# Late low halves and the carried state on VectorE, the diagonal squares of V copied by ScalarE

## The chip, the cores and the metric

The kernel runs on the eight cores of one Trainium2 chip. Core c computes the 128 rows of the output that start at row 128c; it gets the rows of x up to its own, shifted to the end of a 1024-row buffer with zero rows in front, so all cores run the same instructions. No core sends anything to another. The time is that of the slowest core in device microseconds (us). Three runs of the kernel before took 380.56, 387.34 and 402.2 us; their median is 387.34.

## The reference, cut to what matters

One hybrid block on x of 1024 rows by 1024 channels, all in fp32. The matrix products are computed as three products of a rounded high half and a low half each, which is why low halves exist at all.

```python
h = rms_norm(x, norm_w)
proj = h @ W_in                      # qA kA vA zA qB kB vB zB a b gate
yA = diff_attention(qA, kA, vA) * silu(zA)          # 4 heads, two softmaxes each
q, k, v = short_conv(qB, kB, vB)     # width 4, silu; then l2 norm of q, k
# per chunk: solve (I + A) u = beta v, (I + A) w = beta k exp(g)
#            v_new = u - w S ;  o = q_dec S + a_intra v_new
#            S = S * exp(g_last) + k_tail^T v_new
yB = rms_norm(o) * silu(zB)
m = sigmoid(gate_A) * (yA @ W_upA) + sigmoid(gate_B) * (yB @ W_upB)
out = x + m @ W_out
```

## The kernel before, in words

Each engine has its own queue and works through it in order; semaphores join the queues. TensorE's queue is a stream of "jobs" in the order of `ORDER` (projections of k, v, q, z and the gates, transposes, attention, the up projections, the output), into which the steps of the delta rule (gated DeltaNet) are put at fixed places. Those places, and the order of every step on the other engines, come from the table `AT`: for each kind of step a list of numbers on one scale, a tenth of a TensorE slot each. Each engine sorts its own steps by these numbers and runs them in that order, whatever the data does. So the table sets the order, and waits on semaphores set the times.

**Weights and late slabs.** Weights come from HBM in slabs of 128x512. A split slab is rounded by ScalarE into a high half (type fp32r), and the low half is the slab minus its high half. Up to gate 2 the split slabs lie in small rings (`w_raw`, `w_hi`, `w_lo`). The last 56 split slabs are "late": gates 2, 3, 0 and 1 (8 each), the up projection of the delta rule (`upB`, 8) and the output (16). They lie in rings of 16 in `w_late`, `w_late_hi`, `w_late_lo`. ScalarE makes all 56 late high halves (L868). Of the late low halves GpSimd makes the even ones (L762, 28) and VectorE the odd ones (L1991, 28). TensorE waits for a slab's low half before it starts on the slab (L1413 gates, L1502 `upB`, L1718 and L1719 output).

**The delta rule.** The 1024 rows are 8 tiles of 128. For each pair of tiles the inverse V of a triangular matrix is built: 16x16 blocks by columns on VectorE, then 32x32 blocks (`V32` and its transpose `X32`, both in `VX32`), then 64 and 128 by corner products. The 32x32 blocks have to stand on the diagonal of V, which is 8 matrices (two tiles, four heads) of 128x128, with zeros around them: `place_V` on GpSimd (L789) writes all of V, 128x1024, as `V32` spread four times and multiplied by `quad_of`, a mask of ones and zeros. ScalarE then copies in the corners (L1058, L1063). The same for X is done by ScalarE with two copies of 32 partitions each (L1050).

**The state.** After tile t the state S (four heads, 128x128 each) is the old state times exp(g_last) plus a product in PSUM. GpSimd makes the first factor, `Sg` (`carry`, L795), and VectorE adds PSUM to it (`carried`, L2194). TensorE then multiplies k by S (L1597), VectorE forms the right side `r_in` (L2087, four instructions of 128x128), TensorE solves (L1605), ScalarE takes `v_new` (L1032), TensorE makes the next product (L1611). Six of these updates have a carried factor (t = 1 to 6); the first is a copy (L2196).

**The end.** Per head of the attention: scores (L1695), maxima with the mask (L1959) and their negation (L1962) on VectorE, exponentials on ScalarE (L1219), the combination `prob_c` (L1975) on VectorE, transposes on TensorE (L1454), their copy by ScalarE (L1194), the product with v (L1462). Then the merging of the two branches (L2029, L2036), its transposes (L1712), the high and low halves of them (L1229, L2041), and the output: 16 slabs by three products (L1718, L1719, L1723).

GpSimd also takes the small powers (L826, L830, L833, L837), two other low halves (L810, L813) and the first eight low halves of the kernel (L756).

Of the kernel before, what the change touches and what calls it, by code (L numbers as in the profile page):

```python
# [73 lines left out]
class Job:  # L74
# [43 lines left out]
    "ACT tap0": [949, 1033, 1141, 1189, 2229, 2268, 2454, 2724, 3275, 3648, 3682, 3708, 4168, 4214, 4315, 4474, 7748, 7770, 7866,
        7899],
    "ACT tanh": [1083, 1310, 1683, 1893, 2431, 2579, 2884, 3005, 3839, 3920, 4033, 4138, 4601, 4631, 4948, 4992, 7777, 7958, 7959,  # L120
        7976],
# [24 lines left out]
    "ACT late_hi": [8611, 8634, 8731, 9021, 9209, 9233, 9250, 9257, 9275, 9290, 9369, 9505, 9643, 9645, 9648, 9656, 9681, 9807,  # L146
        9829, 9863, 9885, 9908, 9971, 10100, 10122, 10194, 10217, 10222, 10224, 10227, 10229, 10249, 10271, 10302, 10348, 10583,
        10767, 10800, 10866, 10888, 11071, 11148, 11187, 11211, 11236, 11260, 11307, 11488, 11511, 11566, 11589, 11612, 11635,
        11658, 11682, 11705],
# [34 lines left out]
    "DVE tap": [981, 1015, 1049, 1078, 1112, 1169, 1224, 1304, 1649, 1687, 1825, 1859, 2250, 2271, 2299, 2321, 2328, 2545, 2679,  # L184
        2728, 2809, 2838, 2892, 2947, 3312, 3742, 3831, 3838, 3869, 3886, 3950, 3986, 4010, 4032, 4066, 4100, 4183, 4197, 4240,
        4269, 4325, 4347, 4355, 4374, 4649, 4733, 4799, 4914, 7752, 7755, 7770, 7778, 7835, 7874, 7885, 7894, 7910, 7921, 7951,
        7960],
    "DVE silu": [1140, 1768, 1797, 1940, 2651, 2756, 3034, 3149, 3982, 3994, 4039, 4170, 4704, 4868, 4977, 5031, 7891, 7971, 7983,
        7994],
# [2078 lines left out]
```

## Time and profile before

| | |
|---|---|
| median of three runs | 387.34 us (380.56 to 402.2) |
| the profiled execution | 383.32 us |
| its span on the slowest core (core 3) | 381.5 us |
| spans of the eight cores | 374.3 to 381.5 us |
| TensorE busy | 364.9 us, 96% |
| VectorE busy | 270.3 us, 71% |
| ScalarE busy | 231.3 us, 61% |
| GpSimd busy | 105.0 us, 28% |
| HBM | 49.61 MB read, 131 GB/s over the span |

The busy time of an engine is the time in which at least one of its instructions is running; matmuls overlap, so a busy TensorE is not always at its peak pace. A line such as L1991 is a line of the kernel before, and a group is all instructions of a line that touch the same tiles. A wait is idle time of an engine directly before an instruction, put down to the instruction that ended it. "PEclk" is the clock granted to TensorE, as a share of full speed.

### The profile page before, as it was taken

The page shows a single profiled execution, that of the slowest core. Times are in us where ns is not written, and L with a number is a line of the kernel's source. Part 1 is how long each engine was busy: PE and PEld are TensorE (multiplying, and loading weights), DVE is VectorE, ACT ScalarE, POOL GpSimd, SP SyncE. Part 2 cuts the span into 40 slices and gives each one's busy share as a digit, 9 for nine tenths or more (in the row PEclk, how much of TensorE's full clock was granted, in tenths as well). Part 3 has the DMA queues.
Part 4 walks back from the last instruction along what each step waited for, and adds up shares of the span by engine and source line. Part 5 has one row for each costly group of instructions (what it writes and reads, how often), then busy time and mean ns, then how long its engine had stood idle before and what let it go on. Part 6 is the DMA issues. An engine that isn't in the chain of part 4 may idle for free.

```text
span 381.5 us, 7385 instructions; the slowest of 8 cores (374.3 to 381.5 us)
## 1 busy us (share of the span) xinstructions
PE 364.9 (96%) x2688; PEld 288.9 (76%) x2688; DVE 270.3 (71%) x690; ACT 231.3 (61%) x528; POOL 105.0 (28%) x91
## 2 busy tenths in 40 slices
PE   0899999999999999999999999999999999999986
PEld 0687668777787778888788888789888757778655
DVE  2668789569999797899844953733845268978785
ACT  2777663666856695766676252345834576996560
POOL 2554000030000216103410302440023273564652
PEclk9999999999999999999958999999999999999999
DMA  7966253732435033226513413407795358667771
GB/s 202 270 189 135 67 82 80 146 62 75 118 80 129 10 82 78 68 57 138 167 32 83 107 34 83 112 12 211 180 262 193 96 194 270 214 213 229 232 263 55
DMA packets 27307, 50.62 MB, mean 133 GB/s; under 512 B 3760, under 2 KB 4232, under 8 KB 27272
## 3 DMA queue, kind: packets, MB, share of 16 engines
q1 hardware_dynamic: 26056, 48.04, 45.8%
q10 hardware_dynamic: 1216, 2.12, 3.0%
q8 instruction: 21, 0.34, 0.4%
q14 instruction: 14, 0.11, 0.1%
HBM read 49.61 MB, written 0.54 MB: 131 GB/s over the span
## 4 chain that ended last, share of the span: by engine, by line
PE 81%; DVE 8%; DMA 4%; ACT 2%; SPq 2%; issue 2%; ACTq 0%; DVEq 0%
PE PS L1354 8%; PE PS L1358 8%; PE PS L1356 8%; PE PS L1413 6%; PE PS L1338 4%; PE PS L1336 4%; PE PS L1334 4%; DMA kv<-in_x 4%; PE PS L1403 3%; PE PS L1695 2%; PE PS L1378 2%; PE PS L1597 2%; PE PS L1390 2%; PE PS L1605 2%; PE PS L1462 2%; PE PS L1419 2%
## 5 line engine op out<-in xcount | busy, mean ns | idle before, releaser
L860 ACT ACTIVATE w_hi<-w_raw 128x512 fp32r<-128x512 f32 x62 | 38.5, 628 | 26.6 <-PE PS L1358 22.9
L1985 DVE TENSOR_TENSOR w_lo<-w_raw,w_hi 128x512 fp32r<-128x512 f32 x56 | 38.0, 685 | 17.6 <-ACT w_hi L860 17.5
L762 POOL TENSOR_TENSOR w_late_lo<-w_late,w_late_hi 128x512 fp32r<-128x512 f32 x28 | 38.4, 1393 | 30.5 <-ACT w_late_hi L868 30.5
L1354 PE MATMUL PS<-w_hi,h_hi 128*128 128x512 f32 x112 | 44.9, 401 | 0.0
L1358 PE MATMUL PS<-w_hi,h_lo 128*128 128x512 f32 x112 | 44.9, 401 | 0.0
L1356 PE MATMUL PS<-w_lo,h_hi 128*128 128x512 f32 x112 | 44.6, 398 | 0.0
L837 POOL TENSOR_TENSOR s_r<-s_ss,neg_half 128x8 f32<-128x8 f32 x9 | 17.0, 1884 | 80.7 <-DVE s_ss L1931 80.6
L1848 DVE SCALAR_TENSOR_TENSOR kv<-pre,half_conv,kv 128x512 f32<-128x512 f32 x48 | 35.2, 746 | 3.5 <-ACT kv L964 3.1
L868 ACT ACTIVATE w_late_hi<-w_late 128x512 fp32r<-128x512 f32 x56 | 31.7, 628 | 0.1
L1334 PE MATMUL PS<-h_hi,w_hi 128*128 128x512 f32 x76 | 30.4, 400 | 0.4 <-DVE w_lo L1985 0.4
L1338 PE MATMUL PS<-h_hi,w_lo 128*128 128x512 f32 x76 | 30.7, 404 | 0.0
L1336 PE MATMUL PS<-h_lo,w_hi 128*128 128x512 f32 x76 | 30.1, 396 | 0.0
L1991 DVE TENSOR_TENSOR w_late_lo<-w_late,w_late_hi 128x512 fp32r<-128x512 f32 x28 | 26.0, 955 | 5.6 <-ACT w_late_hi L868 5.6
L1354 PEld LDWEIGHTS PS<-w_hi,h_hi 128*128 128x128 f32 x112 | 21.4, 191 | 4.8 <-issue 0.8
L1356 PEld LDWEIGHTS PS<-w_lo,h_hi 128*128 128x128 f32 x112 | 21.3, 190 | 4.2
L1358 PEld LDWEIGHTS PS<-w_hi,h_lo 128*128 128x128 f32 x112 | 21.2, 189 | 4.1
L789 POOL TENSOR_TENSOR V<-VX,quad_of 128x1024 f32<-128x1024 f32 x4 | 8.3, 2087 | 42.2 <-DVE VX L2182 42.2
L1336 PE MATMUL PS<-h_lo,w_early 128*128 128x512 f32 x48 | 19.6, 407 | 0.0
L1334 PE MATMUL PS<-h_hi,w_early 128*128 128x512 f32 x48 | 19.4, 405 | 0.0
L1338 PE MATMUL PS<-h_hi,w_early 128*128 128x512 f32 x48 | 19.0, 395 | 0.0
L1263 PE MATMUL PS<-ident,kv 128*128 128x128 f32 x64 | 11.4, 332 | 6.5 <-DVE kv L1774 5.7
L1334 PEld LDWEIGHTS PS<-h_hi,w_hi 128*128 128x128 f32 x76 | 14.3, 188 | 3.5 <-DVE w_lo L1985 0.8
(321 smaller groups left out, 906.1 us busy)
## 6 DMA issues: line engine op xcount, KB each, us to landing
w_raw<-in_w_in SPq DMA_DIRECT2D x92, 256.0 KB, 3.6
w_late<-in_w_in SPq DMA_DIRECT2D x18, 512.0 KB, 5.0
kv<-in_x SPq DMA_DIRECT2D x8, 512.0 KB, 9.4
w_late<-in_w_out SPq DMA_DIRECT2D x8, 512.0 KB, 5.3
grow<-g_dram ACTq DMA_DIRECT2D x8, 256.0 KB, 3.7
w_late<-in_w_up_gdn SPq DMA_DIRECT2D x4, 512.0 KB, 5.7
w_late<-in_w_up_da SPq DMA_DIRECT2D x4, 512.0 KB, 5.3
key_mask<-in_mask SPq DMA_DIRECT2D x1, 512.0 KB, 5.2
```

What stands on the lines that cost most here:

```text
L762: pool.tensor_tensor(late_lo(s), place, late_hi(m).bitcast(F32), ALU.subtract).then_inc(late_lo_ready.sem, 1)
L860: act.activation(hi, place, ACT.Copy).then_inc(w_hi_ready.sem, 1)
L868: act.activation(late_hi(m), place, ACT.Copy).then_inc(late_hi_ready.sem, 1)
L1334: pe.matmul(bank, hi[:, cols], h_hi[:, k, toks], start=k == 0, stop=False)
L1336: pe.matmul(bank, hi[:, cols], h_lo[:, k, toks], start=False, stop=False)
L1338: mm = pe.matmul(bank, lo[:, cols], h_hi[:, k, toks], start=False, stop=k == NK - 1)
L1354: pe.matmul(bank, h_hi[:, k, toks], hi, start=k == 0, stop=False)
L1356: pe.matmul(bank, h_hi[:, k, toks], lo, start=False, stop=False)
L1358: mm = pe.matmul(bank, h_lo[:, k, toks], hi, start=False, stop=k == NK - 1)
L1848: dve.scalar_tensor_tensor(out=dst, in0=window(tap), scalar=half_conv[:, channel, tap:tap + 1], in1=dst, op0=ALU.mult, op1=ALU.add).then_i ...
L1985: dve.tensor_tensor(lo, slab_place(s)[0], hi.bitcast(F32), ALU.subtract).then_inc(w_lo_ready.sem, 1)
L1991: dve.tensor_tensor(late_lo(s), slab_place(s)[0], late_hi(m).bitcast(F32), ALU.subtract).then_inc(late_lo_dve_ready.sem, 1)
```

## The change

All 56 late low halves are made by VectorE; the 28 that GpSimd made take their old numbers with them into VectorE's table, and the two semaphores of the late low halves become one. The product `Sg` is dropped: `carried` on VectorE now does four instructions of 128x128, one for each head, that multiply S by exp(g_last) and add PSUM at once. `place_V` is moved to ScalarE with its old numbers: V is cleared once by GpSimd, early, and for each pair four copies of 32 partitions put the blocks on the diagonal. `quad_of` and `Sg` are gone.

```diff
-    "POOL Vd": [3893, 4507, 5405, 7422],
-    "POOL carry": [4141, 4441, 5123, 6085, 6790, 7123],
-    "POOL late_lo": [8641, 8761, 9240, 9260, 9298, 9404, 9646, 9672, 9729, 9901, 9954, 10009, 10153, 10223, 10243, 10295, 10493,
-        10545, 10808, 10896, 11102, 11251, 11307, 11373, 11541, 11620, 11688, 11767],
...
-    "DVE late_lo": [8762, 9050, 9247, 9305, 9541, 9567, 9741, 9807, 9838, 10075, 10093, 10128, 10258, 10321, 10403, 10433, 10727,
-        10759, 10829, 10956, 11199, 11319, 11513, 11572, 11651, 11713, 11828, 11873],
+    "DVE late_lo": [8641, 8761, 8762, 9050, 9240, 9247, 9260, 9298, 9305, 9404, 9541, 9567, 9646, 9672, 9729, 9741, 9807, 9838, 9901,
+        9954, 10009, 10075, 10093, 10128, 10153, 10223, 10243, 10258, 10295, 10321, 10403, 10433, 10493, 10545, 10727, 10759, 10808,
+        10829, 10896, 10956, 11102, 11199, 11251, 11307, 11319, 11373, 11513, 11541, 11572, 11620, 11651, 11688, 11713, 11767, 11828,
+        11873],
...
+    "ACT Vd": [3893, 4507, 5405, 7422],
...
-            def split_late_lo(s):
-                m, place = SLABS[s].late, slab_place(s)[0]
-                pool.wait_ge(late_hi_ready.sem, late_hi_ready.at(m))
-                pool.tensor_tensor(late_lo(s), place, late_hi(m).bitcast(F32), ALU.subtract).then_inc(late_lo_ready.sem, 1)
...
             def clear_V():
                 pool.memset(X[:, :, :], 0.0).then_inc(consts_ready.sem, 1)
-            def place_V(p):
-                pool.wait_ge(v32_ready.sem, v32_ready.at(p))
-                if p > 0:
-                    pool.wait_ge(vnew_mm.sem, vnew_mm.at(2 * p - 1))
-                pool.tensor_tensor(V[:, :, :].rearrange("p g (b i) -> p g b i", i=SUB32), V32[:, :, :].unsqueeze(2).broadcast_to([P, PAIR, 4, SUB32]),
-                                   quad_of[:, :].unsqueeze(1).unsqueeze(3).broadcast_to([P, PAIR, 4, SUB32]), ALU.mult).then_inc(v_blocks.sem, 1)
-            def carry(t):
-                pool.wait_ge(egl_ready.sem, egl_ready.at(t))
-                pool.wait_ge(s_ready.sem, s_ready.at(t - 1))
-                pool.tensor_tensor(Sg[:, :, :], S[:, :, :], egl[:, t, :].unsqueeze(2).broadcast_to([P, HEADS, P]), ALU.mult).then_inc(sg_ready.sem, 1)
+                pool.memset(V[:, :, :], 0.0).then_inc(consts_ready.sem, 1)
-                elif what == "Vd":
-                    place_V(arg)
-                elif what == "carry":
-                    carry(arg)
-                elif what == "late_lo":
-                    split_late_lo(arg)
...
+            def place_V(p):
+                act.wait_ge(v32_ready.sem, v32_ready.at(p))
+                if p > 0:
+                    act.wait_ge(vnew_mm.sem, vnew_mm.at(2 * p - 1))
+                else:
+                    act.wait_ge(consts_ready.sem, N_CONSTS + 2)
+                for q in range(4):
+                    r = slice(SUB32 * q, SUB32 * (q + 1))
+                    ins = act.activation(V[r, :, r], V32[r, :, :], ACT.Copy)
+                ins.then_inc(v_blocks.sem, 1)
...
             def late_slab(s):
-                if m % 2:
-                    pe.wait_ge(late_lo_dve_ready.sem, late_lo_dve_ready.at(m // 2))
-                else:
-                    pe.wait_ge(late_lo_ready.sem, late_lo_ready.at(m // 2))
+                pe.wait_ge(late_lo_ready.sem, late_lo_ready.at(m))
...
-                dve.tensor_tensor(late_lo(s), slab_place(s)[0], late_hi(m).bitcast(F32), ALU.subtract).then_inc(late_lo_dve_ready.sem, 1)
+                dve.tensor_tensor(late_lo(s), slab_place(s)[0], late_hi(m).bitcast(F32), ALU.subtract).then_inc(late_lo_ready.sem, 1)
...
-                timed("DVE", "late_lo", LATE_SPLIT_SLABS[1::2]), timed("DVE", "delta_rows", [None]))
+                timed("DVE", "late_lo", LATE_SPLIT_SLABS), timed("DVE", "delta_rows", [None]))
...
             def carried(t):
                 dve.wait_ge(s_mm.sem, s_mm.at(t))
-                    dve.wait_ge(sg_ready.sem, sg_ready.at(t - 1))
-                    dve.tensor_tensor(S[:, :, :], Sg[:, :, :], bank4(B_S), ALU.add).then_inc(s_ready.sem, 1)
+                    dve.wait_ge(egl_ready.sem, egl_ready.at(t))
+                    dve.wait_ge(s_ready.sem, s_ready.at(t - 1))
+                    for h in range(HEADS):
+                        ins = dve.scalar_tensor_tensor(out=S[:, h, :], in0=S[:, h, :], scalar=egl[:, t, h:h + 1], in1=bank4(B_S)[:, h, :],
+                                                       op0=ALU.mult, op1=ALU.add)
+                    ins.then_inc(s_ready.sem, 1)
```

The first place is VectorE's queue near its end. `y_own` (L2014) is the last head's output of the attention branch, `gates` and `prob_c` are the merge of the two branches, `o_ms` a mean, `w_lo<-PS,w_hi` the low half of its transpose; each `w_late_lo` is one slab of the output weights. Before:

```order
L2003 TENSOR_SCALAR z<-z,l_inv 128x128
L2021 SCALAR_TENSOR_TENSOR gates<-gates,scratch 128x512
L2008 TENSOR_SCALAR o_ms<-o_ss,l_sq 128x1
L1991 TENSOR_TENSOR w_late_lo<-w_late,w_late_hi 128x512
L2014 SCALAR_TENSOR_TENSOR y_own<-o_raw,o_r,z 128x128
L1991 TENSOR_TENSOR w_late_lo<-w_late,w_late_hi 128x512
L2029 SCALAR_TENSOR_TENSOR gates<-gates,PS 128x256 x2
```

With the change:

```order
L1979 TENSOR_SCALAR z<-z,l_inv 128x128
L1997 SCALAR_TENSOR_TENSOR gates<-gates,scratch 128x512
L1967 TENSOR_TENSOR w_late_lo<-w_late,w_late_hi 128x512
L1984 TENSOR_SCALAR o_ms<-o_ss,l_sq 128x1
L1967 TENSOR_TENSOR w_late_lo<-w_late,w_late_hi 128x512 x2
L1990 SCALAR_TENSOR_TENSOR y_own<-o_raw,o_r,z 128x128
L1967 TENSOR_TENSOR w_late_lo<-w_late,w_late_hi 128x512 x3
L2005 SCALAR_TENSOR_TENSOR gates<-gates,PS 128x256 x2
```

Six low halves stand where two did: two more ahead of `y_own`, and three instead of one between `y_own` and the first gate of the merge. Behind the last `prob_c` row nine stand where five did:

```order
L2012 TENSOR_TENSOR prob_c<-gates 128x256
L1967 TENSOR_TENSOR w_late_lo<-w_late,w_late_hi 128x512
L2017 SCALAR_TENSOR_TENSOR w_lo<-PS,w_hi 128x256
L1967 TENSOR_TENSOR w_late_lo<-w_late,w_late_hi 128x512 x2
L2017 SCALAR_TENSOR_TENSOR w_lo<-PS,w_hi 128x256
L1967 TENSOR_TENSOR w_late_lo<-w_late,w_late_hi 128x512 x4
L2017 SCALAR_TENSOR_TENSOR w_lo<-PS,w_hi 128x256 x2
L1967 TENSOR_TENSOR w_late_lo<-w_late,w_late_hi 128x512 x2
```

The second place is ScalarE's queue at the fourth pair of tiles. `kv<-PS` are the four copies that take v of the last four tiles out of PSUM and free its banks, `V<-PS` the corners. Before:

```order
L1173 ACTIVATE kv<-PS 128x512
L1041 ACTIVATE Y<-PS 128x256
L1173 ACTIVATE kv<-PS 128x512 x2
L1058 ACTIVATE V<-PS 32x8x32 x2
L1050 ACTIVATE X<-VX 32x8x32 x2
```

With the change:

```order
L1153 ACTIVATE kv<-PS 128x512
L1008 ACTIVATE Y<-PS 128x256
L1153 ACTIVATE kv<-PS 128x512
L1028 ACTIVATE V<-VX 32x8x32 x4
L1153 ACTIVATE kv<-PS 128x512
L1036 ACTIVATE V<-PS 32x8x32 x2
L1017 ACTIVATE X<-VX 32x8x32 x2
```

The four new copies of V stand between the third and the fourth copy of v.

## Rows read from the trace of the kernel before

**Rows 1.** The cores: span and mean granted TensorE clock.

```profile
core 3: 381.5 us, clock 0.987
```

**Rows 2.** The page: busy time, share of the span, instructions.

```profile
PE 364.9 (96%) x2688; PEld 288.9 (76%) x2688; DVE 270.3 (71%) x690; ACT 231.3 (61%) x528; POOL 105.0 (28%) x91
```

**Rows 3.** Windows: stretch, its length, busy of each engine (instructions), PEclk, DMA share, GB/s.

```profile
303.00:332.00 29.00, 28.95 (x129) 18.20 (x128) 22.72 (x45) 23.38 (x50) 17.07 (x13) 1.00 0.75 243
332.00:360.00 28.00, 28.00 (x150) 22.27 (x151) 20.83 (x44) 21.66 (x52) 14.84 (x13) 1.00 0.73 230
360.00:381.50 21.50, 17.28 (x68) 11.44 (x66) 15.32 (x22) 7.86 (x17) 10.32 (x8) 1.00 0.45 150
```

**Rows 4.** Waits of TensorE from 278 us on (all), and one of its weight load.

```profile
PE PS L1712 <- DVE prob_c L2036: 0.6, 2, 0.3
PE PS L1507 <- ACT yT L1233: 0.4, 1, 0.4
PEld PS L1597 <- DVE S L2194: 0.3, 1, 0.3
```

**Rows 5.** Groups by line: busy us, mean ns of one, idle before.

```profile
L1985 DVE TENSOR_TENSOR w_lo<-w_raw,w_hi 128x512 fp32r<-128x512 f32 x56 | 38.0, 685 | 17.6 <-ACT w_hi L860 17.5
L762 POOL TENSOR_TENSOR w_late_lo<-w_late,w_late_hi 128x512 fp32r<-128x512 f32 x28 | 38.4, 1393 | 30.5 <-ACT w_late_hi L868 30.5
L1991 DVE TENSOR_TENSOR w_late_lo<-w_late,w_late_hi 128x512 fp32r<-128x512 f32 x28 | 26.0, 955 | 5.6 <-ACT w_late_hi L868 5.6
```

**Rows 6.** Windows of VectorE's late low halves alone: stretch, length, busy (instructions).

```profile
303.00:360.00 57.00, 14.66 (x19) 1.00 0.74 236
360.00:381.50 21.50, 8.89 (x7) 1.00 0.45 150
```

**Rows 7.** Timeline of VectorE and GpSimd, late: start, us, what, [idle before].

```profile
327.46 3.79 POOL L762 TENSOR_TENSOR w_late_lo<-w_late,w_late_hi 128x512 fp32r<-128x512 f32 x3
329.14 0.88 DVE L1998 TENSOR_TENSOR l_sq<-l_inv 128x1 f32<-128x1 f32 x1
352.19 0.16 DVE L1998 TENSOR_TENSOR l_sq<-l_inv 128x1 f32<-128x1 f32 x1
347.92 1.29 DVE L1991 TENSOR_TENSOR w_late_lo<-w_late,w_late_hi 128x512 fp32r<-128x512 f32 x2
```

**Rows 8.** Timeline: the tail's last low halves and their use; the last combination and its.

```profile
373.66 1.71 DVE L1991 TENSOR_TENSOR w_late_lo<-w_late,w_late_hi 128x512 fp32r<-128x512 f32 x2
376.97 0.39 PE L1719 MATMUL PS<-w_late_lo,w_hi 128*128 128x512 f32 x1
346.45 1.28 DVE L1975 SCALAR_TENSOR_TENSOR prob_c<-prob,coef 128x1024 f32<-128x1024 f32 x1
349.11 1.04 PE L1454 MATMUL PS<-ident,prob_c 128*128 128x128 f32 x8
```

**Rows 9.** Timeline of ScalarE and TensorE near 332 us.

```profile
331.35 1.09 ACT L1194 ACTIVATE probT<-PS 128x512 f32<-128x512 f32 x2 [0.48 <-PE PS L1462]
332.00 0.50 PE L1502 MATMUL PS<-w_late_hi,ybT_hi 128*128 128x512 f32 x1
```

**Rows 10.** Timeline: the state of tile 4, its product, and the right side.

```profile
226.62 0.69 DVE L2194 TENSOR_TENSOR S<-Sg,PS 128x512 f32<-128x512 f32 x1 [3.68 <-PE PS L1611]
227.36 1.16 PE L1597 MATMUL PS<-S,kv 128*128 128x128 f32 x8
229.01 1.12 DVE L2087 SCALAR_TENSOR_TENSOR r_in<-PS,token_scalars,v_in 128x128 f32<-128x128 f32 x4
```

**Rows 11.** V: its placing now, X's copies on ScalarE, and the fourth pair.

```profile
L789 POOL TENSOR_TENSOR V<-VX,quad_of x4: 1894/2073/2307, 123.8 to 252.4; 128x1024 f32<-128x1024 f32 x4
L1050 ACT ACTIVATE X<-VX x8: 398/415/418, 122.8 to 256.0; 32x256 f32<-32x256 f32 x8
253.03 1.29 ACT L1173 ACTIVATE kv<-PS 128x512 f32<-128x512 f32 x2 [0.27 <-PE PS L1358]
255.10 1.62 PE L1390 MATMUL PS<-h_own,w_raw 128*128 128x131 f32 x12
```

More of the change, by code:

```diff
@@ L111 @@
     "POOL a_pow": [10472, 10631, 10995, 11207],
[4 rows of a table removed]
[4 rows of a table added]
     "ACT ab_w": [739],
     "ACT channels": [878, 914, 998, 1106, 2158, 2194, 2247, 2287, 3164, 3213, 3239, 3261, 4125, 4144, 4194, 4235],
[L118 to L121, printed above, removed]
+    "ACT tap0": [949, 1033, 1141, 1189, 2229, 2268, 2454, 2724, 3275, 3648, 3682, 3708, 4168, 4214, 4315, 4474, 7748, 7770, 7866, 7899],
+    "ACT tanh": [1083, 1310, 1683, 1893, 2431, 2579, 2884, 3005, 3839, 3920, 4033, 4138, 4601, 4631, 4948, 4992, 7777, 7958, 7959, 7976],
     "ACT ab": [1167, 1288],
@@ L145 @@
     "ACT q_sq": [8020],
[L146 to L149, printed above, removed]
+    "ACT late_hi": [8611, 8634, 8731, 9021, 9209, 9233, 9250, 9257, 9275, 9290, 9369, 9505, 9643, 9645, 9648, 9656, 9681, 9807, 9829,
+        9863, 9885, 9908, 9971, 10100, 10122, 10194, 10217, 10222, 10224, 10227, 10229, 10249, 10271, 10302, 10348, 10583, 10767, 10800,
+        10866, 10888, 11071, 11148, 11187, 11211, 11236, 11260, 11307, 11488, 11511, 11566, 11589, 11612, 11635, 11658, 11682, 11705],
     "ACT own_hi": [9069],
@@ L179 @@
     "PE scores": [9250, 9650, 9840, 10230],
[4 rows of a table removed]
[L184 to L189, printed above, removed]
[4 rows of a table added]
+    "DVE tap": [981, 1015, 1049, 1078, 1112, 1169, 1224, 1304, 1649, 1687, 1825, 1859, 2250, 2271, 2299, 2321, 2328, 2545, 2679, 2728,
+        2809, 2838, 2892, 2947, 3312, 3742, 3831, 3838, 3869, 3886, 3950, 3986, 4010, 4032, 4066, 4100, 4183, 4197, 4240, 4269, 4325,
+        4347, 4355, 4374, 4649, 4733, 4799, 4914, 7752, 7755, 7770, 7778, 7835, 7874, 7885, 7894, 7910, 7921, 7951, 7960],
+    "DVE silu": [1140, 1768, 1797, 1940, 2651, 2756, 3034, 3149, 3982, 3994, 4039, 4170, 4704, 4868, 4977, 5031, 7891, 7971, 7983, 7994],
     "DVE log_decays": [1331],
@@ L197 @@
     "DVE first": [3201, 4792, 5770],
-    "DVE col": [3274, 3341, 3403, 3442, 3479, 3514, 3567, 3587, 3631, 3673, 3685, 3707, 3728, 3771, 4825, 4845, 4875, 4893, 4942,
-        5005, 5026, 5086, 5212, 5225, 5266, 5301, 5305, 5309, 5842, 5871, 5899, 5925, 6109, 6186, 6230, 6297, 6319, 6339, 6359,
-        6387, 6520, 6529],
+    "DVE col": [3274, 3341, 3403, 3442, 3479, 3514, 3567, 3587, 3631, 3673, 3685, 3707, 3728, 3771, 4825, 4845, 4875, 4893, 4942, 5005,
+        5026, 5086, 5212, 5225, 5266, 5301, 5305, 5309, 5842, 5871, 5899, 5925, 6109, 6186, 6230, 6297, 6319, 6339, 6359, 6387, 6520, 6529],
     "DVE spread": [3788, 4089, 5317, 6610],
@@ L405, in hybrid_block @@
         even_odd = sb(ctx, "even_odd", [P, 2])
-        quad_of = sb(ctx, "quad_of", [P, 4])
         row_sq = sb(ctx, "row_sq", [P, NT])
@@ L538, in hybrid_block @@
         out_mm, yA_last_mm, yA_last = sig("out_mm"), sig("yA_last_mm"), sig("yA_last")
-        N_CONSTS, N_UNITS = 9, 6
+        N_CONSTS, N_UNITS = 9, 5
         A2_AB, A2_ABS, A2_G, A2_BETA, A2_DECAY = 1, 4, 24, 26, 27
@@ L837, in run @@
                     pool.tensor_tensor(s_r[:, t, :], s_ss[:, t, :], neg_half[:, 0:8], ALU.pow).then_inc(s_pow.sem, 1)
-            events = in_order(timed("POOL", "clear", [None]), timed("POOL", "Vd", range(PAIRS)), timed("POOL", "carry", range(1, OWN)), timed("POOL", "lo", SPLIT_SLABS[6:POOL_SPLITS]),
-                              timed("POOL", "own_lo", [None]), timed("POOL", "yb_lo", [None]), timed("POOL", "late_lo", LATE_SPLIT_SLABS[0::2]),
+            events = in_order(timed("POOL", "clear", [None]), timed("POOL", "lo", SPLIT_SLABS[6:POOL_SPLITS]),
+                              timed("POOL", "own_lo", [None]), timed("POOL", "yb_lo", [None]),
                               timed("POOL", "ab", [None]), timed("POOL", "a_pow", range(HEADS)), timed("POOL", "kp", range(len(KP))),
@@ L1080, in run @@
                     place_X(arg)
+                elif what == "Vd":
+                    place_V(arg)
                 elif what == "decay":
@@ L1236, in _ @@
             events = in_order(
-                timed("ACT", "decay", range(NT)), timed("ACT", "quads", range(NT)), timed("ACT", "Xd", range(PAIRS)), timed("ACT", "own_decay", [None]), timed("ACT", "k_tail", range(OWN)),
+                timed("ACT", "decay", range(NT)), timed("ACT", "quads", range(NT)), timed("ACT", "Xd", range(PAIRS)), timed("ACT", "Vd", range(PAIRS)), timed("ACT", "own_decay", [None]), timed("ACT", "k_tail", range(OWN)),
                 timed("ACT", "v_in", range(NT)), timed("ACT", "v_new", range(NT)),
@@ L1822, in _ @@
             dve.tensor_scalar(neg_unit[:, :], unit[:, 0:1], -1.0, None, ALU.mult).then_inc(units_ready.sem, 1)
-            dve.reduce_sum(quad_of[:, :], ident[:, :].rearrange("p (b i) -> p b i", i=SUB32), AX.X).then_inc(units_ready.sem, 1)
             dve.reduce_sum(even_odd[:, :], block_of[:, :].rearrange("p (q e) -> p e q", e=2), AX.X).then_inc(units_ready.sem, 1)
```

4 lines of the change are left out of this document (1 added, 3 removed), and 16 rows, old and new, of the table AT.

## The prediction, made before the changed kernel was run

> **What bounds the kernel now.** I read the page's busy times first, then the windows of the last stretch, then TensorE's waits, and last the timelines around each instruction that the change touches. TensorE is busy for 364.9 of 381.5 us, VectorE for 71% and GpSimd for 28% [rows 2]. In the windows from 303 to 360 us TensorE has no gap at all, and in the last 21.5 us it is busy for 17.3 [rows 3]. From 278 us on it waits for other engines 1.0 us in all, for a merge on VectorE and a copy on ScalarE, never for a low half; its weight load waits once for S, 0.3 us [rows 4]. So TensorE's own stream of matmuls sets the end. A change on the other three engines gives back at most what TensorE waits for, about 1 us, and costs time only where it makes something late that TensorE wants at that moment. The question is therefore one of slack, place by place. The reader should see in rows 2 to 4 that GpSimd's slowness is not what ends any of TensorE's waits. The slowest core is also the one with a lower granted clock, 0.987 [rows 1].
>
> **The 28 low halves moved to VectorE.** GpSimd takes 1393 ns for one, VectorE 955 ns for one of its late ones, but 685 ns for the same shape in the stretch where GpSimd does little [rows 5]. What stretches them shows in rows 7: while GpSimd runs three low halves (327.46 to 331.25), VectorE's one-column product of two SBUF inputs takes 0.88 us; later, beside no low half of GpSimd, the same instruction takes 0.16. The pair of low halves at 347.92 takes 1.29 us, so a second one behind a first costs 1.29 - 0.685 = 0.61 us. The waiting is GpSimd's doing, and the change takes GpSimd's low halves out. I take 0.61 us each; the other bound is the 0.96 of today. The Trainium skill ("SBUF — State Buffer", "Who interferes with whom") says that a VectorE instruction with two SBUF inputs and a GpSimd instruction that reads SBUF share a read port, and that the later one blocks fully; by that rule, with which these two rows agree, the stretching goes away and the price is the unstretched one.
>
> From 303 to 360 us VectorE is busy 22.72 + 20.83 = 43.55 us [rows 3], 14.66 of it with 19 low halves [rows 6]; 28.89 us are other work. GpSimd makes as many low halves there (19), so 38 at 0.61 give 23.2, together 52.1 of 57 us, 91% where it was 76%. It fits, and part of the other work shrinks too, as the 0.88 does. From 360 us on VectorE is busy 15.32 us [rows 3], 8.89 of it with 7 low halves [rows 6], so 6.43 of other work; 14 low halves at 0.61 are 8.5, together 15.0 us. The tail is no heavier than today.
>
> In order of the queue: each maximum and combination of the attention now has one to three more low halves ahead of it, 0.6 to 1.8 us, and some of these have been waiting for scores anyway. The last combination, at 346.45 + 1.28 = 347.7, is used at 349.11 [rows 8]; it comes about 0.9 us later, within its slack of 1.4. One place is tight. The second maximum of a head comes 0.65 us later, and its exponential, on ScalarE, pushes the copies behind it. ScalarE copies the transposes in two instructions from 331.35 on (1.09 us for both, so the first ends near 331.95), and TensorE starts the second half of `upB` at 332.00, on the first of them [rows 9]; ScalarE had 0.48 us of idle before it, so about 0.15 us of the push arrive. In the tail the last low half ends at 373.66 + 1.71 = 375.4 and is used at 376.97 [rows 8]; with all of them at 0.61 and none blocked, it ends earlier. **Sum of this part: +0.15 us.**
>
> **The carried state.** Now one VectorE instruction of 0.69 us; then four of 128x128 with a scalar and one PSUM input. The nearest row is `r_in`, four in 1.12 us [rows 10]: +0.43 each, 2.6 us of VectorE over six tiles. (Below it the bound is today's 0.69: nothing. Above it, nothing nearer is longer.) GpSimd's product lay beside TensorE's work and was never waited for. On the path the longer update counts once: S of tile 4 ends at 226.62 + 0.69 = 227.31 and TensorE takes it at 227.36 [rows 10], the one place in the waits where S is late [rows 4]. At the other tiles fill matmuls lie between. **+0.43 us.** The right side behind it moves with it, and the low half behind that has over a microsecond.
>
> **V on ScalarE.** GpSimd's 128x1024 product takes about 2.1 us. The four copies have the shape of X's, 415 ns [rows 11]: 4 x 0.415 = 1.66 us for a pair, 6.6 in all, on ScalarE in line. So V itself is ready no later; what stands behind it in ScalarE's queue is. For the first pair the corner copy comes 0.8 us later, which is TensorE's slack for it (+0.0 to +0.1; I take 0.05). At the second and third pair ScalarE waits for TensorE soon behind, and the copies fall into that idle time. At the fourth pair they stand between the third and fourth copy of v: that pair ran 253.03 to 254.32 [rows 11] and the fourth now ends at about 253.6 + 1.6 + 0.6 = 255.8. TensorE takes the bank of that copy in the run of 12 matmuls that begins at 255.10 [rows 11], in its second quarter, near 255.4: **+0.4 us.** Bounds: nothing, if that bank is wanted later than I read, and 1.66 for each of four pairs, 6.6.
>
> Clearing V once and dropping `quad_of` are beside other work at the start and cost nothing: GpSimd, busy for 28% of the span [rows 2], has next to nothing else to do when V is cleared, and VectorE loses one short instruction.
>
> **The sum.** 0.15 + 0.43 + 0.05 + 0.4 = +1.0 us. The profiled execution took 383.3, with a span of 381.5; so 384.3 of the same kind. The median of the three runs, 387.3, lies 4.0 above the profiled one, in a spread of 22 us; the likeliest median of new runs lies somewhat above the profile's, so I say 385. About 2%, 7.7 us, is what a measurement of this kernel can tell from no change.
>
> **Rivals.**
>
> *VectorE becomes the bound (slower).* If its low halves stay dear, because something other than GpSimd stretches them (the landing slabs at a DMA share of 0.75 [rows 3], for one), VectorE needs 28.89 + 38 x 0.96 = 65.4 us in a stretch of 57, 8.4 too many, and in the tail 6.43 + 14 x 8.89/7 = 24.2 of 21.5, 2.7 too many. It decides from (57 - 28.89)/38 = 0.74 us for a low half on. Then 383.3 + 1.0 + 5 to 11 = 389 to 395, the middle at 392. Against it: the 0.16 beside the 0.88 [rows 7], and pairs and fours at 0.61. For it: the load is 91% in an in-order queue, where a wait for a late high half is not made up. The Trainium skill ("Perfetto Trace Analysis", "Optimizing Scalar/DVE Operations") speaks against the change here: it advises to move work off a saturated VectorE, even to GpSimd, though it adds that the shared port may spoil that. Chance 0.12.
>
> *The push on ScalarE arrives (slower, small).* If three of the four pairs' copies of V lie on TensorE's path by the whole 1.66 us, 5 more: 383.3 + 0.6 + 5 = 389. Against it: ScalarE is busy for 61% [rows 2], and the queue behind has idle time. Chance 0.10.
>
> *The freed port pays (faster, small).* If TensorE's waits in the end, 1.0 us [rows 4], go away because the merge and its neighbours are no longer stretched, and the added 1.0 us is covered: 382.3. More isn't there to be had while TensorE is busy without a gap. Chance 0.13.
>
> The forecast, within 1 us of the sum: 0.65.
>
> **How the numbers follow.** The range reaches down to 380, just below the fastest run shown, which holds the gain and the lowest of runs without a change; and up to 394, which takes in the ScalarE rival and most of the VectorE one, and medians like the one shown. Faster by over 2% would need the spread alone or a clock effect: 0.03. Slower by over 2%, above 391 from a profile like this one, is more than half of the VectorE rival and a share of the other: 0.11. Within 2%: 0.86.
>
> **What would show it.** VectorE's late low halves at a mean near 0.69 us, 56 of them, about 36 to 39 us busy; the one-column products at 0.16. TensorE without a gap from 303 to 360 us and no wait for a low half. S as four instructions of some 1.1 us, and a TensorE wait for it of about half a microsecond at one tile. ScalarE busy 6 to 7 us longer. A short hold of the q projection at the fourth pair. I would be wrong if low halves stay at 0.8 or more, or if TensorE shows waits for `w_late_lo` or for the exponentials' followers of more than 2 us together.

## The result, and the profile after

The changed kernel took 383.70 us in its profiled execution (383.32 before). Compared with runs of the kernel before on the same chip it took **1.0083 times as long, 95% interval 1.0043 to 1.0122**: 3.2 us more (1.6 to 4.7), where the prediction's sum was 1.0. The plain medians of 12 runs each, 393.92 and 383.42 us, lie further apart only because six runs of the one and four of the other fell into a slower state of a whole die, near 402 us, and one run before, the 387.34, lies apart as well; all ratios, medians and counts of cores below leave such runs out.

The page of the changed kernel, beside [rows 2]:

```profile
PE 364.4 (95%) x2688; PEld 288.0 (75%) x2688; DVE 274.8 (72%) x735; ACT 237.1 (62%) x544; POOL 51.9 (14%) x54
```

GpSimd fell from 105.0 to 51.9 us, VectorE rose by 4.5 and ScalarE by 5.8. VectorE took over 28 low halves and got only 4.5 us busier: all 56 now take 37.2 us where its own 28 took 26.0, since only one is still held up, and other work of it that was stretched before got shorter too. The groups by line (busy us, mean ns of one | idle before), beside [rows 5]:

```profile
L1967 DVE TENSOR_TENSOR w_late_lo<-w_late,w_late_hi 128x512 fp32r<-128x512 f32 x56 | 37.2, 705 | 6.6 <-ACT w_late_hi L835 6.5
L2172 DVE SCALAR_TENSOR_TENSOR S<-S,egl,PS 128x128 f32<-128x128 f32 x24 | 6.7, 342 | 6.2 <-PE PS L1588 6.2
```

The timeline of VectorE and of GpSimd at 327 us, and of VectorE again at 333, beside [rows 7]:

```profile
327.09 1.67 POOL L780 TENSOR_TENSOR ybT_lo<-yT,ybT_hi 128x512 fp32r<-128x512 f32 x1 [20.72 <-ACT ybT_hi L1190]
...
327.51 1.79 DVE L1967 TENSOR_TENSOR w_late_lo<-w_late,w_late_hi 128x512 fp32r<-128x512 f32 x1
333.27 0.16 DVE L1974 TENSOR_TENSOR l_sq<-l_inv 128x1 f32<-128x1 f32 x1
```

One low half took 1.79 us where the median of the 56 is 0.68. It ran beside the one large SBUF product that GpSimd has left there, which ends at 327.09 + 1.67 = 328.76. The Trainium skill ("SBUF — State Buffer", "Who interferes with whom") says that a VectorE instruction with two SBUF inputs contends with a GpSimd instruction that reads SBUF, and that the shared port is an exclusive lock. An estimate by it: VectorE's would do its work from 328.76 on and end 0.68 later, at 329.44; it ended at 329.30. The trace agrees to 0.14 us.

The stretches of the attention (length, busy of PE, PEld, DVE, ACT, POOL, then PEclk) on the slowest core, core 1, beside [rows 3]:

```profile
303.00:332.00 29.00, 29.00 (x131) 18.53 (x130) 24.11 (x45) 23.14 (x49) 4.24 (x3) 1.00 0.81 245
332.00:360.00 28.00, 27.85 (x151) 22.07 (x150) 25.14 (x63) 21.72 (x52) 2.40 (x4) 1.00 0.71 226
360.00:382.00 22.00, 17.80 (x69) 11.64 (x67) 14.29 (x30) 8.27 (x18) 0.54 (x1) 1.00 0.49 155
```

TensorE is about as full as before; VectorE is busy for 24.11 + 25.14 = 49.3 of 57 us, and for 14.3 of 22 in the tail. Next to nothing was lost there.

**Where it was lost.** The spans of the eight cores differ by several us in either kernel, so I compared, core by core, when the same TensorE instruction starts, and took the steps of that difference by place. Each entry is the median over eight cores (smallest, largest), in us, against core 6 of the kernel before, which is the yardstick because it had neither a stop nor a lower clock there. The columns are places in the run, and "behind it" is the stretch behind the third pair. The first row is the scatter that the kernel before has among its own cores.

```
                   97 us       1st pair    3rd pair      behind it     tile 4     4th pair    320-328
                               110-140     186-191       191-205       205-230    240-256
before           0.0 (..1.2)   0.00      0.35 (0..1.5)  0.0 (0..4.0)   0.00      0.01       0.03 (0..1.5)
the change       0.0 (..0.6)   0.21      0.68 (0.7..1.2) 0.0 (0..4.1)  0.40      0.56       0.11 (0.1..0.1)
low halves only  0.0 (..0.3)   0.02      0.21 (0..0.6)  0.0 (0..0.0)  -0.02      0.01       0.11 (0.1..0.1)
V only           0.0 (..0.6)   0.22      0.69 (0.7..1.5) 0.0 (0..4.2) -0.04      0.56       0.01 (0..0.7)
state only       0.7 (..3.5)   0.02      0.40 (0..0.9)  0.0 (0..0.0)   0.42      0.01       0.00
```

So against that core the change loses 0.2 us at the first pair, 0.68 at the third, 0.4 at tile 4 and 0.56 at the fourth pair, on every core; at the third pair the kernel before loses 0.35 at its own median. Here is the third pair on core 6, which has a full clock in both profiles. ScalarE before (start, us, what, [idle before]):

```profile
187.51 0.63 ACT L860 ACTIVATE w_hi<-w_raw 128x512 fp32r<-128x512 f32 x1 [0.28 <-PE PS L1403]
188.55 0.38 ACT L1041 ACTIVATE Y<-PS 128x256 f32<-128x256 f32 x1 [0.41 <-PE PS L1650]
```

And with the change:

```profile
186.96 1.68 ACT L1028 ACTIVATE V<-VX 32x256 f32<-32x256 f32 x4
188.66 0.63 ACT L827 ACTIVATE w_hi<-w_raw 128x512 fp32r<-128x512 f32 x1
189.20 0.36 ACT L1008 ACTIVATE Y<-PS 128x256 f32<-128x256 f32 x1
```

Before, ScalarE had 0.28 + 0.41 us of idle there; the four copies need 1.68. And the waits of TensorE on that core in the changed kernel:

```profile
PE PS L1637 <- ACT Y L1008: 0.6, 1, 0.6
PE PS L1574 <- DVE S L2172: 0.3, 1, 0.3
PE PS L1367 <- ACT kv L1153: 0.3, 1, 0.3
```

The first is new and is the third pair. It shows on cores 2, 3, 4 and 6; on the other four TensorE stopped by itself a little ahead of it, for 0.34 to 0.53 us, and found the Y copy done. The others are tile 4 and the fourth pair (for the last, the wait is read behind work that already started a little late, so the step is larger than the wait).

**The second loss: the clock.** In both profiles the slowest core is the one whose TensorE ran at 0.50 of its clock, 1.2 GHz, for some 10 us just behind the third pair (0.53 of full speed in 192 to 194, 0.50 up to 200, 0.70 in 200 to 204). Stretches of core 3 before:

```profile
188.00:190.00 2.00, 1.55 (x31) 0.98 (x29) 1.97 (x5) 0.98 (x2) 1.89 (x1) 1.00 0.18 61
192.00:194.00 2.00, 2.00 (x12) 1.76 (x9) 1.84 (x4) 1.94 (x5) 0.11 (x1) 0.53 0.00 0
194.00:200.00 6.00, 6.00 (x44) 5.43 (x43) 2.62 (x9) 3.77 (x10) 0.00 (x0) 0.50 0.20 48
200.00:204.00 4.00, 4.00 (x17) 3.32 (x16) 1.91 (x4) 1.80 (x5) 0.00 (x0) 0.70 0.38 101
```

And with the change, of core 1, then of core 6:

```profile
188.00:190.00 2.00, 1.51 (x36) 0.99 (x35) 1.87 (x5) 1.94 (x6) 0.61 (x1) 1.00 0.05 11
192.00:194.00 2.00, 2.00 (x15) 1.78 (x14) 2.00 (x6) 1.64 (x3) 0.00 (x0) 0.50 0.15 19
194.00:200.00 6.00, 6.00 (x39) 5.25 (x38) 2.96 (x9) 4.05 (x10) 0.00 (x0) 0.50 0.17 43
...
188.00:190.00 2.00, 1.39 (x49) 1.03 (x45) 1.11 (x3) 1.95 (x6) 1.37 (x1) 1.00 0.04 8
194.00:200.00 6.00, 6.00 (x41) 5.10 (x40) 3.87 (x9) 5.20 (x14) 0.00 (x0) 1.00 0.22 60
```

On all three TensorE stood still for 0.45 to 0.61 us between 188 and 190; on two of them the clock fell after it. On neither of the two was it an engine that TensorE waited for. On core 3 before and on core 1 after it stopped by itself, by their timelines 26 matmuls into a run of 32; only core 6, which kept its clock, waited for the Y copy. Core 3 before, then core 1 after:

```profile
PE PS L1650 <- issue: 0.6, 1, 0.6
...
PE PS L1627 <- issue: 0.5, 1, 0.5
```

So the changed kernel's own profile does not show that the new wait brings the half clock; that needs counts over many runs. The starts of such a core slip by 4.6 us from the fall on (4.0 of them in the column behind the pair), and its mean clock over the run is 0.987. Each run lists the clock of every core, so it can be counted how often that happens. That became the second theory of the experiments: the wait at the third pair costs its 0.7 us and also makes the half clock more frequent, and since the time is that of the slowest of eight cores, one such core is enough.

### The profile page after: what moved, and what is told of

Read it like the earlier page. It is cut to its first block, busy times and chain, and to the rows that moved or that the text cites. A ratio compares the mean times of both kernels' runs of the same rounds, so it can differ in the third digit from the quotient of the medians.

```text
span 382.0 us, 7404 instructions; the slowest of 8 cores (376.6 to 382.0 us)
## 1 busy us (share of the span) xinstructions
PE 364.4 (95%) x2688; PEld 288.0 (75%) x2688; DVE 274.8 (72%) x735; ACT 237.1 (62%) x544; POOL 51.9 (14%) x54
## 4 chain that ended last, share of the span: by engine, by line
PE 76%; DVE 11%; DMA 4%; ACT 4%; issue 3%; SPq 2%; ACTq 0%; DVEq 0%
PE PS L1331 8%; PE PS L1335 8%; PE PS L1333 8%; PE PS L1390 4%; PE PS L1315 4%; DMA kv<-in_x 4%; PE PS L1311 4%; PE PS L1313 4%; PE PS L1380 3%; PE PS L1355 2%; PE PS L1574 2%; PE PS L1582 2%; PE PS L1396 2%; PE PS L1367 2%; PE PS L1484 2%
## 5 line engine op out<-in xcount | busy, mean ns | idle before, releaser
L1967 DVE TENSOR_TENSOR w_late_lo<-w_late,w_late_hi 128x512 fp32r<-128x512 f32 x56 | 37.2, 705 | 6.6 <-ACT w_late_hi L835 6.5
L1311 PEld LDWEIGHTS PS<-h_hi,w_hi 128*128 128x128 f32 x76 | 14.3, 188 | 3.5 <-DVE w_lo L1961 0.8
L1315 PEld LDWEIGHTS PS<-h_hi,w_lo 128*128 128x128 f32 x76 | 14.3, 188 | 2.8 <-issue 0.2
L1313 PEld LDWEIGHTS PS<-h_lo,w_hi 128*128 128x128 f32 x76 | 14.3, 188 | 2.8
L1243 PE MATMUL PS<-ident,kv 128*128 128x128 f32 x64 | 10.3, 308 | 5.8 <-DVE kv L1751 3.9
```

Of the source, the lines that this page charges most:

```text
L1311: pe.matmul(bank, hi[:, cols], h_hi[:, k, toks], start=k == 0, stop=False)
L1313: pe.matmul(bank, hi[:, cols], h_lo[:, k, toks], start=False, stop=False)
L1315: mm = pe.matmul(bank, lo[:, cols], h_hi[:, k, toks], start=False, stop=k == NK - 1)
L1967: dve.tensor_tensor(late_lo(s), slab_place(s)[0], late_hi(m).bitcast(F32), ALU.subtract).then_inc(late_lo_ready.sem, 1)
```

## The experiments

Ratios are to the kernel before, run on the same chip. "Cores" counts the cores whose mean clock was below 0.994, "runs" the runs with at least one. In the profiles the cores below that line, twelve in all, are those at half clock behind the third pair, for 10.2 us (which alone gives a mean of 0.987) or 6.8 us (0.991); a single fall elsewhere took 3.4 us and left 0.995 or more. In the other runs only the mean is known, not the place of a fall. The first row is from the runs of the kernel before beside the ten experiments; those beside the change itself have no clocks on record. The ratios of different rows come from different chips in part.

```
                                    ratio   95% interval       cores       runs
before (three groups of runs)       1                         23 of 528   22 of 66
the change                          1.0083  1.0043 to 1.0122  12 of 48     6 of 6
1 low halves only                   1.0000  0.9974 to 1.0026   1 of 88     1 of 11
2 V only                            1.0067  1.0031 to 1.0103  13 of 80     8 of 10
3 carried state only                1.0041  1.0011 to 1.0070   5 of 88     4 of 11
4 change, V later                   1.0106  1.0066 to 1.0145  23 of 48     6 of 6
5 change, high half behind          1.0037  1.0004 to 1.0069   3 of 88     3 of 11
6 change, product ahead of wait     1.0051  1.0014 to 1.0088  10 of 88     7 of 11
7 change, three repairs             0.9997  0.9965 to 1.0028   1 of 96     1 of 12
8 before, Y late                    1.0122  1.0072 to 1.0172  17 of 48     6 of 6
9 change, four repairs              0.9978  0.9937 to 1.0018   1 of 56     1 of 7
10 low halves and carried state     1.0014  0.9975 to 1.0052   5 of 88     4 of 11
```

### 1. The low halves alone

```diff
-timed("POOL", "late_lo", LATE_SPLIT_SLABS[0::2]) ... timed("DVE", "late_lo", LATE_SPLIT_SLABS[1::2])
+timed("DVE", "late_lo", LATE_SPLIT_SLABS)
```

> Only the first part: all 56 late low halves on VectorE; V and the carried product stay on GpSimd. Queue theory: this part costs nothing (0 to +0.1 us against the kernel before): TensorE has no wait for a low half, VectorE's late low halves fall to a mean near 0.70 us, and the waits of 0.7 to 1.1 us for probT that three of the eight cores show before at about 326 us go away, so that the ratio lies at 1.000, if anything 0.998. Rival (the low halves are the cost, VectorE in the attention): a ratio of 1.005 or more, and drift of TensorE's starts between 280 and 372 us of over 1 us.

The ratio is 1.0000. Half of the low halves changed engine and no time moved. One low half takes VectorE 705 ns, against 955 before, and that without any other part of the change:

```profile
L1979 DVE TENSOR_TENSOR w_late_lo<-w_late,w_late_hi 128x512 fp32r<-128x512 f32 x56 | 37.3, 705 | 10.0 <-ACT w_late_hi L859 9.9
```

The late transposes of the attention, for which three cores of the kernel before waited 0.7 to 1.1 us, are now late by 0.1 us on every core. TensorE's wait on core 0 before:

```profile
PE PS L1502 <- ACT probT L1194: 1.1, 1, 1.1
```

And here:

```profile
PE PS L1490 <- ACT probT L1185: 0.2, 1, 0.2
```

### 2. V alone

```diff
-    "POOL Vd": [3893, 4507, 5405, 7422],
+    "ACT Vd": [3893, 4507, 5405, 7422],
```

(with `place_V` on ScalarE and the clearing of V, as in the change)

> Only V: four copies on ScalarE for each pair, V cleared once; low halves and carried product as before. Queue theory: +0.2 us at the first pair, +0.65 at the third (TensorE waits 0.6 us for the Y copy of L1008, which stands behind the four copies), +0.55 at the fourth, nothing at the second: +1.4 us, a ratio of 1.0037. Rival (clock): TensorE's new wait at the third pair lies just ahead of the stretch in which one core in the profiles before and after ran at half the clock; if it brings that stretch on more cores, the ratio is that of the whole change, 1.006 to 1.010, with at least one core at a clock of 0.987 in every undisturbed run. Rival (low halves): 1.001 or less.

All the steps of the table for V are here: 0.22, 0.69 and 0.56, together 1.5 us or 1.0038. The ratio is 1.0067, 2.6 us, and the half clock came on 13 of 80 cores where the kernel before had 23 of 528. That fits the second theory, though the expectation said every run and it was 8 of 10. This kernel's profile also has a core on which nothing but the new wait stands ahead of the fall. On core 4 TensorE waited for the Y copy and did not stop by itself; here are the wait and the stretches:

```profile
PE PS L1664 <- ACT Y L1032: 0.6, 1, 0.6
190.00:192.00 2.00, 1.39 (x49) 1.02 (x44) 0.72 (x2) 1.95 (x6) 1.79 (x1) 1.00 0.03 8
194.00:200.00 6.00, 6.00 (x42) 5.21 (x42) 2.69 (x10) 4.33 (x11) 0.00 (x0) 0.50 0.19 46
```

### 3 and 10. The carried state, alone and beside the low halves

```diff
-dve.tensor_tensor(S[:, :, :], Sg[:, :, :], bank4(B_S), ALU.add)
+for h in range(HEADS): dve.scalar_tensor_tensor(out=S[:, h, :], in0=S[:, h, :], scalar=egl[:, t, h:h + 1], in1=bank4(B_S)[:, h, :], op0=ALU.mult, op1=ALU.add)
```

> Only the carried state: four scalar_tensor_tensor of 128x128 on VectorE in place of GpSimd's product and VectorE's sum. Queue theory: four take 1.08 us where one took 0.69, and they are late at one tile only, tile 4 at 221 us: +0.4 us, a ratio of 1.001. Rival (every one of the six updates delays TensorE): 6 x 0.4 = 2.4 us, 1.006.

> Low halves and carried state on VectorE, V still on GpSimd: the carried state once more, without the copies of V and beside low halves that cost nothing. Queue theory: a step of 0.4 us at tile 4 and 0.1 at 326 us, the ratio 1.001, and the 1.0041 of the state alone was largely scatter of the wait at 97 us for a table that makes a round trip through HBM (0 to 3.5 us on the cores of that profile, ahead of any carried state). Rival (the longer update costs 1.6 us): 1.004 again, with steps at more tiles than one. In neither are cores at 0.987 more frequent than before.

Both profiles have one step at tile 4, 0.42 us on every core, and none at another tile. The ratios, 1.0041 and 1.0014, both allow 0.42 of 381 us, which is 1.0011, the first only at its edge. In that one's profile the place at 97 us, ahead of all carried states, cost 0.7 us at the median and 3.5 at most; TensorE waits there for a low half, since VectorE stood behind a table that comes back from HBM (waits of core 1):

```profile
PE PS L1325 <- DVE w_lo L1976: 2.2, 1, 2.2
DVE gam L2071 <- DMA grow<-g_dram: 2.1, 2, 1.8
```

The kernel before has the same wait, of 0 to 1.2 us. Whether the excess in the third experiment is scatter of this kind throughout was not settled; that the longer update costs 1.6 us is not excluded by its ratio alone, but no step of that size shows at a carried state.

### 4. The change, V placed later

```diff
-    "ACT Vd": [3893, 4507, 5405, 7422],
+    "ACT Vd": [3893, 4507, 5441, 7449],
```

> The whole change, but V's copies of the third pair stand behind the Y copy and the X copies (number 5441 for 5405), and those of the fourth pair behind the last copy of v (7449 for 7422). Queue theory: against the changed kernel the waits at the third and the fourth pair go away, 1.2 us; left are 0.2 (first pair), 0.4 (tile 4) and 0.1: +0.8 us against the kernel before, a ratio of 1.002. Rival (clock): if the wait at the third pair also brings the slow clock, this kernel has fewer cores at 0.987 and stands at 1.000 to 1.002 too, but e2 then at 1.006 or more. Rival (low halves): still 1.006 or more. If the place behind the X copies makes V's corner copy late instead, TensorE shows a new wait for V (L1036) of up to 1.2 us.

The queue theory's 1.002 was missed: the ratio is 1.0106. At the fourth pair the step of 0.56 is gone (0.01). At the third the last sentence of the expectation came true, and more with it. ScalarE's timeline on core 6, then TensorE's wait, then the stretches:

```profile
191.43 1.69 ACT L1028 ACTIVATE V<-VX 32x256 f32<-32x256 f32 x4
193.21 0.76 ACT L1036 ACTIVATE V<-PS 32x256 f32<-32x256 f32 x2
```

```profile
PE PS L1650 <- ACT V L1036: 1.1, 1, 1.1
```

```profile
192.00:194.00 2.00, 1.03 (x8) 0.83 (x8) 1.97 (x5) 1.85 (x6) 0.36 (x1) 1.00 0.00 0
194.00:200.00 6.00, 5.88 (x41) 5.35 (x42) 2.37 (x8) 5.22 (x12) 0.00 (x0) 0.51 0.21 49
```

The corners now wait for V, TensorE for the corners, and in this profile the starts of five cores of eight slipped by another 3.4 us or more at half clock; over six runs it was 23 of 48 cores. A longer wait at the same pair, more cores at 1.2 GHz: the kernel is no faster than the change itself although the two waits that the edit aimed at are gone.

### 8. The kernel before, with only the Y copy late

The chain so far rests on V. This one leaves all three parts of the change out.

```diff
-    "ACT Xd": [3871, 4464, 5440, 7510],  "ACT hi": [... 5383, 5418, 5445, 5628 ...]
+    "ACT Xd": [3871, 4464, 5430, 7510],  "ACT hi": [... 5383, 5418, 5431, 5628 ...]
```

> The kernel before with one alteration in ScalarE's order at the third pair: the X copies and the next high half stand ahead of the Y copy instead of behind it (5440 to 5430 and 5445 to 5431), 1.35 us in all; V, the low halves and the state stay where they are. Clock theory: TensorE waits about 0.9 us for Y there, and this alone brings the half clock on as many cores as the change did or more (over 12 of 48); the ratio is 1.008 to 1.012. Rival (the half clock comes from something else in the change, or by chance): TensorE waits 0.9 us and no core more than before is at 0.987; the ratio is 1.0025.

Nothing but the order of a few instructions on ScalarE is altered (the two X copies and a high half now stand ahead of the Y copy), and the kernel is 1.0122 times as long. The waits of core 6, then its stretches:

```profile
PE PS L1660 <- ACT Y L1041: 0.8, 1, 0.8
PE PS L1650 <- issue: 0.4, 1, 0.4
```

```profile
188.00:190.00 2.00, 1.17 (x41) 0.86 (x42) 0.26 (x1) 0.90 (x2) 1.76 (x1) 1.00 0.03 8
190.00:192.00 2.00, 2.00 (x29) 1.96 (x20) 1.45 (x3) 1.83 (x4) 0.00 (x0) 0.60 0.00 0
192.00:200.00 8.00, 8.00 (x51) 7.03 (x50) 4.55 (x13) 4.67 (x12) 0.00 (x0) 0.50 0.14 36
```

Core 6 had both kinds of stop. Core 5 of this profile fell too, with the 0.8 us of the Y copy alone; the other six had the same wait and kept their clock. The step at the third pair is 0.94 us at the median, which is 1.0025; the rest goes with the half clock, on 17 of 48 cores where the kernel before in the same comparison had 10 of 192. The rival (something else in the change, or chance) falls: the late Y copy alone makes the half clock more frequent. The Trainium skill ("TensorE: Matmul & The Clock Gate", "HAM oscillation — how this bites in real kernels") describes a kernel in which TensorE waits for data and goes on at half its clock after each wait; here the half clock also came behind stops, of 0.5 to 2.0 us together, but only on some of the cores that had them.

### 5, 6, 7, 9. Taking the waits out of the change one by one

```diff
 5:  "ACT Vd": [..., 7422] -> [..., 7449]; "ACT hi": 5418 -> 5444
 6:  ahead of the wait for the sum on VectorE: Sg = S * exp(g_last) as one 128x512 product; behind it: S = Sg + PS
 7:  5 and 6; "ACT hi": 3898 -> 3978
 9:  7; "ACT hi": 5445 -> 5453
```

> The whole change, but at the third pair the high half that stood between V's copies and the Y copy is put behind V's corner copy (5418 to 5444; V stays at 5405), and at the fourth pair V stands behind the last copy of v (7449). Clock theory: the Y copy then starts 0.1 us late instead of 0.65, TensorE's wait at the third pair is at most 0.1 us where nothing else holds it, and with it the cores at 0.987 fall from one in four (12 of 48 with the change) to what the kernel before has (6 of 192): the ratio to the kernel before is 1.002 to 1.003 (0.2 first pair, 0.4 tile 4, 0.1 at 326 us, of 380), and most undisturbed runs have no core below 0.99. Rival (copies of V cost by their load on ScalarE, wherever they stand): 1.006 or more, and cores at 0.987 in most runs.

> The whole change, but VectorE multiplies S by exp(g_last) as one product of 128x512 ahead of its wait for the sum, and adds PSUM behind it in one instruction, as before. Queue theory: VectorE waits for TensorE ahead of the update anyway, so the product lies in that wait and S is ready 0.4 us earlier at tile 4: the step of +0.41 us at 221 us goes away, the other steps stay, the ratio falls from 1.008 to 1.007. Rival (VectorE's load is what costs, 1.38 us for an update where the four took 1.08): the step stays or new ones come, 1.009 or more. Clock theory: nothing changes ahead of the third pair, so a fourth of the cores stay at 0.987.

> The whole change with both edits of this call's other two kernels, and at the first pair the high half behind V's corner copy too (3898 to 3978). Queue and clock theory: left of the change's steps is 0.1 us at 326 us; the ratio to the kernel before is 1.000 to 1.001, with cores at 0.987 as rare as before. Rival (the change as such costs, by loads on ScalarE and VectorE): 1.005 or more.

> The kernel with all three repairs (V's place at the third and fourth pair, the high half of the first pair behind V's corner copy, the product of the state ahead of the wait), and the next high half of the third pair (5445 to 5453) behind the next Y copy: with three repairs TensorE waited 0.5 us there for that Y copy, which stood behind two high halves. Queue theory: that wait goes away, the step of +0.55 us between 191 and 200 us too; the ratio to the kernel before is 0.999 to 1.000, cores at 0.987 as rare as before. Rival (the load of V's copies arrives somewhere, whatever the order): another wait of 0.5 us takes its place, or the ratio is 1.003 or more.

The steps, as in the table above:

```
                   1st pair    3rd pair      behind it     tile 4     4th pair
5                  0.21      0.22            0.55         0.38       0.01
6                  0.21      0.69            0.00         0.02       0.56
7                  0.01      0.17            0.55         0.03       0.06
9                  0.00      0.32            0.22         0.04       0.01
```

Each edit took out the step it was aimed at, but for the last: in 9 0.22 of the 0.55 behind the third pair stayed. In 5 the wait for the Y copy went, the half clock with it (3 of 88), and the 0.56 of the fourth pair. The ratio is 1.0037 where the change has 1.0083 (1.7 us less, though the intervals overlap), while the next Y copy was now late by 0.55 behind two high halves. Version 7 kept that 0.55, where its expectation had left only 0.1 us of steps. In 6 the product lies in VectorE's wait:

```profile
217.98 0.68 DVE L2171 TENSOR_TENSOR Sg<-S,egl 128x512 f32<-128x512 f32 x1
222.64 0.69 DVE L2175 TENSOR_TENSOR S<-Sg,PS 128x512 f32<-128x512 f32 x1 [3.97 <-PE PS L1589]
```

and the half clock stays about as frequent as in V alone (10 of 88 against 13 of 80), as it should, since the third pair was not touched; the expectation had said a fourth of the cores. Version 7 is level with the kernel before and 9 is at 0.9978, with the half clock on 1 of 96 and 1 of 56 cores. Both beat the change; that 9 beats the kernel before is not shown (the interval reaches 1.0018). All the work that GpSimd gave up is still on the other two engines there. So the work as such costs nothing that these intervals show, at most 1.0028; its places in the queues did.

A release of S head by head, so that TensorE could start on the first quarter of the longer update, was not tried: in this program the product with S goes into the same PSUM bank (`B_S`) from which VectorE would still be reading the other heads.

## Why the prediction was wrong, step by step

- **The late low halves: right.** 705 ns at the mean and 684 at the median where I had said "near 0.69", no wait of TensorE for one, 37.2 us busy, the one-column product at 0.16 us. The sum had +0.15; the step at 320 to 328 us is 0.11 everywhere, where the kernel before has 0 to 1.5, and by itself this part is at 1.0000. The rival in which VectorE becomes the bound did not come. The Trainium skill ("Perfetto Trace Analysis", "Optimizing Scalar/DVE Operations") suggests to take work off a VectorE that is saturated. At 49.3 of 57 us, 86%, it was busy, but no wait of TensorE there was ended by it.
- **The carried state: right in place and size.** +0.43 forecast, 0.40 to 0.42 measured, at tile 4 and nowhere else.
- **The fourth pair: right in mechanism, a little small.** 0.4 forecast, 0.56 measured.
- **The first pair: too small.** 0.05 forecast, 0.21 measured, on every core; the term took the 0.8 us by which the corner copy comes later for nearly all slack, and the slack was smaller.
- **The third pair: this is the step that failed first.** I wrote that "at the second and third pair ScalarE waits for TensorE soon behind, and the copies fall into that idle time". For the second that holds (0.00). For the third it was priced at nothing, without a row, and cost 0.68. I had read the slowest core, core 3:

```profile
188.63 0.63 ACT L860 ACTIVATE w_hi<-w_raw 128x512 fp32r<-128x512 f32 x1 [0.27 <-PE PS L1403]
190.45 0.39 ACT L1041 ACTIVATE Y<-PS 128x256 f32<-128x256 f32 x1 [1.19 <-PE PS L1650]
```

There ScalarE had 0.27 + 1.19 us of idle up to the Y copy, but most of the 1.19 was the echo of TensorE's own stop of 0.55 us. Core 6 has 0.28 + 0.41, and the copies need 1.68, more than either. The rival of the push on ScalarE described this mechanism, with a chance of 0.10; it put 1.66 us on three pairs, and 0.21, 0.00, 0.68 and 0.56 were measured on the four.
- **The clock: the second step that failed, a consequence that no case had.** It had no term in the sum. The page's slowest core had a granted clock of 0.987 [rows 1], and I named it without asking what TensorE had done before it fell. The new wait stands right ahead of that place. In the kernel before 22 of 66 runs have such a core and 44 have none; their median times are 382.83 and 380.96 us, 1.87 apart. With the change 6 of 6 have one. Going from a third of the runs to all of them costs, as an estimate, 2/3 x 1.87 = 1.2 us. The other steps are 0.21 + 0.33 (0.68, less the 0.35 that the kernel before has at its median) + 0.40 + 0.56 + 0.08 = 1.6, so 2.8 together, within the 1.6 to 4.7 measured, where the forecast was within 1 us of 1.0. The experiments 8, 4 and 5 show the link: the half clock on 17 and 23 of 48 cores when that wait is made longer, on 3 of 88 when it is taken away.
- **The predicted time, 385.0, stood between two readings of the same kernel.** I took the profile's 383.3 and leaned towards the shown median of 387.3, so the number lies below that median although the sum was above nought. With more runs the kernel before is at 381 to 383, and 387.3 was the middle of three. The six runs of the change that the ratio uses have their median at 384.96. That this is almost the 385 of the forecast is luck: the base was taken too high and the change too small by about as much.

## What to carry to other kernels

Read the slack of an in-order queue on a core that nothing has disturbed, and on more than one: the slowest core shows idle time that is only the echo of its own trouble. Where the slowest core has a lower granted clock, look up where it fell and what TensorE waited for just before; a change that adds a wait of half a microsecond there can cost several on the cores that fall, and the order of two or three instructions on another engine decides how many do. Moving work to a fuller engine cost nothing measurable here once each moved piece stood where its new queue was waiting anyway.

## What the hardware showed that I had not expected

- TensorE fell to 1.2 GHz for 6.8 or 10.2 us after stops of only 0.5 to 1.1 us, at most 2.0 us where a core had two, on some cores and not on others with the same stop: core 6 after the change stood still for 0.61 us and kept its clock. It costs such a core 3.4 to 4.6 us. Why one core falls and another does not is open.
- At the third pair TensorE stopped by itself in a run of 32 small matmuls on 39 of the 96 cores in the twelve profiles, always after the 26th, for 0.20 to 0.89 us; the profiles show no other engine as its cause.
- A VectorE product of two SBUF inputs takes 0.68 us alone and 1.79 beside one GpSimd product of 1.67.
- Which of the eight cores loses the round trip of the table at 97 us, and how much (0 to 3.5 us), differs from run to run, and at its worst it alone moves a span by more than the whole change.
